# Last FFN pass: a group's root behind the next group's third square, and the last mean among VectorE's scalings

**Profile.** The page is one execution under the profiler, slowest core; times in us unless marked ns, Lnnn a source line. Parts: engine busy times, 40 slices in busy tenths (PEclk is TensorE's granted clock), DMA queues, the critical chain, the costliest instruction groups (busy, mean ns, idle before and its releaser), DMA issues.

```text
span 1617.2 us, 32274 instructions; the slowest of 8 cores (1599.1 to 1617.2 us)
## 1 busy us (share of the span) xinstructions
PE 1462.9 (90%) x12020; PEld 862.8 (53%) x12020; DVE 617.3 (38%) x1522; ACT 462.6 (29%) x1001; POOL 154.1 (10%) x189
## 2 busy tenths in 40 slices
PE   2359899998899898899999999999999999999984
PEld 0138686557555783744444444444444444444663
DVE  0032475449853566311023323323323323323457
ACT  2354434346663576412310010010010010010134
POOL 1001133001100000100000000000000000000033
PEclk9999899985799998999999999999999999999997
DMA  9999899889991957894354454444543543546169
GB/s 203 231 166 164 137 177 146 157 124 169 165 165 27 224 99 198 200 166 74 61 102 79 69 89 78 82 81 74 91 85 62 102 81 64 94 79 129 29 73 149
DMA packets 107702, 191.83 MB, mean 119 GB/s; under 512 B 10352, under 2 KB 27616, under 8 KB 107552
## 3 DMA queue, kind: packets, MB, share of 16 engines
q0 software_dynamic: 79936, 152.58, 59.7%
q1 hardware_dynamic: 27616, 37.20, 7.7%
HBM read 317.12 MB, written 18.31 MB: 207 GB/s over the span
## 4 chain that ended last, share of the span: by engine, by line
PE 74%; DMA 12%; DVE 6%; ACT 3%; issue 3%; SPq 0%; DVEq 0%; ACTq 0%; POOL 0%; POOLq 0%
PE ps L1591 29%; PE ps L1579 27%; PE ps L1491 5%; PE ps L1284 5%; DMA ring<-wada_u 3%; PE ps L1362 3%; DMA fring<-wff_u 2%; DMA xc<-xT 2%; DMA ring<-wout_u 1%; DMA XT<-xT 1%; DVE tmpa L587 1%; PE ps L1252 1%; DMA ring<-win_u 1%; DVE GV L643 1%; DMA gAr<-gAr 1%
## 5 line engine op out<-in xcount | busy, mean ns | idle before, releaser
L1591 PE MATMUL ps<-HID,fring 128*128 128x512 bf16 (+3 forms) x3200 | 485.5, 313 | 0.0
L1591 PEld LDWEIGHTS ps<-HID,fring 128*128 128x128 bf16 x3200 | 253.9, 99 | 222.9
L1579 PE MATMUL ps<-MTA,fring 128*128 128x512 bf16 (+2 forms) x1600 | 272.1, 313 | 5.6 <-DMA fring<-wff_u 3.8
L1187 ACT ACTIVATE rl<-ps 128x512 f32<-128x512 f32 (+2 forms) x200 | 85.9, 458 | 662.0 <-PE ps L1579 661.2
L1579 PE MATMUL ps<-GU,fring 128*128 128x512 bf16 (+2 forms) x1600 | 270.5, 312 | 0.0
L903 DVE TENSOR_TENSOR ACC<-ps,ACC 128x512 f32<-128x512 f32 (+2 forms) x352 | 173.2, 516 | 238.3 <-PE ps L1591 237.3
L849 DVE TENSOR_TENSOR HID<-rl 128x512 bf16<-128x512 f32 (+2 forms) x192 | 93.0, 512 | 356.8 <-ACT rl L1187 356.8
L1579 PEld LDWEIGHTS ps<-MTA,fring 128*128 128x128 bf16 x1600 | 125.9, 98 | 121.9 <-issue 10.0
L1579 PEld LDWEIGHTS ps<-GU,fring 128*128 128x128 bf16 x1600 | 126.3, 98 | 116.7 <-issue 3.3
L502 POOL DMA_DIRECT2D fring<-wff_u x64 | 47.4, 741 | 715.2 <-PE ps L1591 364.1
L1362 PE MATMUL ps<-HT,ring 128*128 128x512 bf16 (+2 forms) x512 | 79.2, 314 | 0.8 <-DMA ring<-win_u 0.8
(11 more groups left out here) (215 smaller groups left out, 1350.4 us busy)
## 6 DMA issues: line engine op xcount, KB each, us to landing
fring<-wff_u POOLq DMA_DIRECT2D x64, 1024.0 KB, 8.8
ring<-wada_u POOLq DMA_DIRECT2D x40, 1024.0 KB, 19.2
ring<-win_u POOLq DMA_DIRECT2D x10, 1024.0 KB, 13.5
ring<-wout_u POOLq DMA_DIRECT2D x10, 1024.0 KB, 17.9
XT<-xT SPq DMA_DIRECT2D x16, 608.0 KB, 36.6
fring<-wada_u POOLq DMA_DIRECT2D x8, 1024.0 KB, 8.8
xc<-xT SPq DMA_DIRECT2D x16, 256.0 KB, 17.3
xc<-xT SPq DMA_DIRECT2D x32, 128.0 KB, 8.7
```

Of the source, the lines that this page charges most:

```text
L1187: e.activation(rl[G % 2][:, 0:n], ps[FBANK[(1, G)]][:, 0:n], AF.Relu).then_inc(f1_a, 1)
L1579: i = e.matmul(ps[FBANK[(1, G)]][:, 0:n], w[:, kc, j % 2, :], tiles_of(MTA if kc < 8 else MTG, kc % 8, (o, n)), start=kc == 0, stop=kc == 15)
L1591: i = e.matmul(ps[FBANK[(2, G)]][:, 0:n], w[:, k8, (m % 4) * 128:(m % 4 + 1) * 128], HID[:, (g * 8 + k8) % 16, o:o + n], start=k8 == 0, st ...
```

**Timings so far.**

| what | us |
|---|---|
| device time, median of 3 runs | 1619.53 (1614.14 to 1619.89) |
| span of the profiled execution, slowest core | 1617.2 (no device time of its own is listed for it) |
| spans of the 8 cores | 1599.1 to 1617.2 |
| TensorE busy | 1462.9 (90% of the span) |
| VectorE / ScalarE busy | 617.3 / 462.6 |
| accumulating stores, 1525 to 1618 us | 6.82 MB, 59.9% of the 16 DMA engines' time in that stretch; 24 issues |

**Reference program.**

```python
def rmsnorm(x, gain):
    x32 = x.astype(jnp.float32)
    y = x32 * lax.rsqrt(jnp.mean(x32 * x32, axis=-1, keepdims=True) + EPS)
    return (y * gain.astype(jnp.float32)).astype(x.dtype)
...
    h = rmsnorm(x, g_pre_ff) * (1 + sc_f) + sh_f
    f = jnp.square(jax.nn.relu(h @ w_ff1)) @ w_ff2
    x = x + gt_f * rmsnorm(f, g_post_ff)
```

**Patch.** ScalarE forms a group's root (`rsqrt`) inside the next group's loop, after its third square, instead of at the end of its own group. VectorE forms the last group's mean after two of the four remaining scalings of the third group and ahead of the product of the sample columns, instead of after all of them.

```diff
@@ VectorE
                     rb4_scale(ti - 1)
                 if ti >= 1 and m >= LAG:
                     y_scale(ti - 1, m - LAG)
-            if ti >= 1:
+            if ti in (1, 2):
                 for m in range(16 - LAG, 16):
                     y_scale(ti - 1, m)
+        y_scale(2, 12)
+        y_scale(2, 13)
+        rb4_scale(3)
+        y_scale(2, 14)
+        y_scale(2, 15)
         e.wait_ge(ff_sq, 64)
         sa = ACC[:, :, TP:TM].rearrange("p m (b t) -> p m b t", t=4)
         e.tensor_tensor(sa, sa, cf[:, :, 1:17].unsqueeze(3).broadcast_to([128, 16, 16, 4]), ALU.mult).then_inc(fr_s, 1)
-        rb4_scale(3)
         e.wait_ge(fr_s, 1)
@@ ScalarE
+        def group_rsqrt(ti):
+            o, n = TAIL[ti]
+            e.wait_ge(rb4_v, ti + 1)
+            rsqrt(RB4[:, o:o + n], rb4_a, 2 * ti)
+
         for ti in range(4):
             o, n = TAIL[ti]
             for m in range(16):
...
                     e.activation(ACC[:, m, o:TP], ACC[:, m, o:TP], AF.Identity, scale=cf[:, m, 0:1]).then_inc(fr_f, 1)
-            e.wait_ge(rb4_v, ti + 1)
-            rsqrt(RB4[:, o:o + n], rb4_a, 2 * ti)
+                if ti >= 1 and m == 2:
+                    group_rsqrt(ti - 1)
+        group_rsqrt(3)
```

**After the run.** The kernel now needs 0.76% less time.

| | before | after |
|---|---|---|
| device time, median (range), us | 1618.38 (1614.14 to 1619.89) | 1604.87 (1604.41 to 1609.53) |
| span of the profiled execution, slowest core, us | 1617.2 | 1607.7 (device time 1609.53) |

The ratio of after to before is 0.9924, with a 95% interval of 0.9905 to 0.9943: 9 to 15 us less. The profiled execution after is the longest of its four.

The account below looks back on a forecast made before the run. TensorE was taken to bound the last FFN pass. The terms summed as 1619.5 - 12.4 (gaps and clock) + 0.8 (given back) - 1.0 (end) = 1606.9 us; the forecast was 1606.5 us, between 1601 and 1612.

Parts of the forecast that it names:

- The gaps: Last FFN pass, three group boundaries: TensorE waits for squares behind the old group's root; about 7.6 us together would go.
- the rival that the root's place alone makes the gap: Group boundaries: only the root's place on ScalarE matters; with an earlier mean gaps stay 2.4 to 2.6 us; no chance given.
- The clock behind the gaps: TensorE's eight-matmul blocks after each boundary gap run at a lower clock; 1.6 us a boundary, 4.8 us in all would go.
- What is given back: Root behind the third square, and four scalings delaying the last group's first adds: 0.8 us taken back as an estimate.
- The end part: Kernel's end: the sample columns' product runs beside the root instead of ahead of it; 1.19 us wait goes, counted 1.0 us.
- The stores: Rival, last pass: accumulating stores limit the shorter stretch, give back 9 us, ending near 1616 us; doubted, no separate chance.

**Why the prediction came out: two halves of a gap, and what was missed.**

The main cause of the 12.2 us is that TensorE no longer waits at the three group boundaries for squares that stood behind the old group's root. With ScalarE's part of the change alone, the median core's last pass took 84.6 us from its first product by ones (TensorE's sum of squares) to the end, against 96.0 us before and 83.8 us with both parts; with VectorE's part alone it took 95.0 us.

- **The gaps.** The prediction put three gaps, 7.6 us together, on the chain of third add, mean, root and square, in front of TensorE. This held. On the slowest core TensorE's waits for squares fell from 8.6 to 1.8 us. Letting one square ahead of the root in place of three cut the first gap from 2.44 to 1.35 us, and forming the mean one add sooner in the old order cut it to 1.45 us: the links stand in series, and the rival that the root's place alone makes the gap falls. The Trainium skill says the same of the queues ("PSUM — Partial Sum Buffer", Engine vs sequencer instructions): ScalarE's and VectorE's queues are strictly first in, first out, and matmuls start in program order. The trace agrees: at the first boundary of the kernel before, the new group's first tile was added by 1535.76 us, its square started at 1538.91 us, behind the root, and TensorE's product by ones for it, which next stood in its order, at 1539.56 us after 2.44 us of idle.

- **The clock behind the gaps.** The prediction added 1.6 us a boundary, 4.8 us in all, for blocks at the lower clock, read from one boundary of the slowest core. On that core the size is right: without the waits its stretch of products by ones is 78.4 - 8.6 = 69.8 us before and 66.8 - 1.8 = 65.0 us after, so 4.8 us were not waiting, and the clock granted over that stretch was 0.93 before and 1.00 after. As a rule for every boundary and core it failed. Cores 1, 2 and 5 came through the first boundary at full clock, and their stretches were shorter for it (76.5 to 76.7 us, the others 78.3 to 78.4 us). Where the clock fell, the five tiles behind the gap took 1.4 to 1.8 us longer, near the 1.6 us forecast; where it did not, at most 0.1 us. Of the kernel before's 24 gaps of 2.43 to 2.79 us, 21 were followed by slow blocks; with the mean formed one add sooner, two of eight gaps of 2.29 to 2.46 us were; no gap cut to 1.76 us or less was.

- **What is given back.** For the root behind the third square and the late first adds of the last group the prediction took 0.8 us back, as an estimate; on the slowest core TensorE still waits 1.13 us at the boundaries. Of it 0.69 us stands at the third boundary, behind VectorE's scalings, which delay the first adds, as the prediction said; this delay was already a part of the old gap. That reading is from the trace alone; moving these scalings was not tried.

- **The end part.** For the last mean, moved ahead of the product of the sample columns, 1.0 us were forecast and 0.9 us measured in each of the three kernels that have VectorE's new order (4.4 to 3.5 us). What binds there now is VectorE's own row of scalings and products, not the root.

- **The stores.** The rival was that the accumulating stores fill the shorter stretch and hold back the last ones. Their share of DMA time in the last pass did rise (59.9% of 92 us before, 65.0% of 83 us after), but the piece from the first product of the end to the end of the span stayed at 13.3 to 13.4 us on six cores; on two it was 13.6 and 13.7 us. At most 0.4 us came back, not 9, and it came in the landing of the last plain store: VectorE's row ahead of it took 9.94 us, and 9.95 us before. On the slowest core the last accumulating store was issued at 1593.1 us and none took over 9.4 us to land (4.4 to 8.5 us before), so all had landed some 5 us before the span's end at 1607.7 us.

- **The sum.** 12.6 us were forecast to go and 12.2 us went from the stretch. The measured 1604.87 us lies 1.6 us under the forecast 1606.5 us, which itself lay 0.4 us under the prediction's own sum without a reason given. Of the 1.6 us, 1.2 us go with the median before, which came out lower with one more run. That the totals lie so close is partly luck: the latest core's arrival at the last pass moved between 1521.2 and 1526.5 us in the six profiled executions, by more than these differences.

**What to carry to other kernels.**

Where an engine in program order feeds a nearly saturated TensorE, put work that waits for a slower chain (a mean, a root) behind as many of the next group's feeding instructions as TensorE can take while the chain runs; count the tiles: at the first boundary one square ahead left a gap of 1.35 us, three left none. Compare such a stretch from its own start, core by core, when the arrival at it scatters more than the change is worth. A gap on TensorE can cost more than its length, so look at the blocks behind it too.

**What the runs showed of the hardware.**

Behind a gap of TensorE in this pass the loss of clock came whole or not at all. No gap of 1.76 us or less had a slow block behind it; 12 of 23 gaps of 2.29 to 2.46 us had, and all 33 gaps of 2.52 to 2.79 us, with blocks of eight 256-column products at up to 1.92 us in place of 1.04 us. Each time the five tiles behind the gap took 1.4 to 1.8 us longer. On the slowest core of the kernel before the granted clock was 0.50 (1.2 GHz) over one stretch at each gap's end (1539.81 to 1543.22 us at the first), and 1.00 (2.4 GHz) from 1543.30 to 1560.20 us, up to the next. Why some gaps of 2.44 us had the loss and others of the same length had not, on different cores of one execution, was not tried and stays open.
